# The expert down product in four 32-column groups, with y rows stored as quarter rows

**Profiler page.** One profiled execution on the slowest core, in us unless ns is written; L12 is line 12 of the kernel. 1 busy time (PEld: TensorE's weight loads), 2 busy tenths in 40 slices (PEclk: granted clock), 3 DMA queues, 4 the chain that ended last, 5 costly groups with the idle time before them and its releaser, 6 DMA issues. The chain is left out here.

```text
span 1810.0 us, 25239 instructions
## 1 busy us (share of the span) xinstructions
PE 1710.1 (94%) x9860; PEld 1305.6 (72%) x9860; DVE 643.6 (36%) x1085; ACT 322.4 (18%) x599; POOL 428.6 (24%) x597
## 2 busy tenths in 40 slices
PE   7999999988869999998999899999999999999957
PEld 6887775547659999887844357778787777878733
DVE  1471003437446664261433843221222222122207
ACT  0010002535521212313001111111111111111111
POOL 3100000220033342000000134434444443443200
PEclk8999998999989999999999889999999999999979
DMA  6576424002020000324231628999999999999647
GB/s 211 188 232 211 151 80 170 12 15 68 24 70 9 28 13 1 95 78 146 87 145 48 279 77 299 364 354 363 374 366 358 363 359 356 358 362 357 246 162 307
DMA packets 108108, 352.27 MB, mean 195 GB/s; under 512 B 17205, under 2 KB 38797, under 8 KB 88956
## 3 DMA queue, kind: packets, MB, share of 16 engines
q1 hardware_dynamic: 87860, 303.48, 46.3%
q0 software_dynamic: 20176, 47.80, 7.5%
HBM read 333.49 MB, written 34.06 MB: 203 GB/s over the span
## 5 line engine op out<-in xcount | busy, mean ns | idle before, releaser
L2263 PE MATMUL PS<-w_gu,moe_xt 128*96 128x128 f32 x2048 | 384.0, 274 | 0.0
L2262 PE MATMUL PS<-moe_xt,w_gu 128*128 128x96 f32 x1920 | 348.3, 263 | 3.5 <-DVE moe_xt L2374 3.5
L2262 PEld LDWEIGHTS PS<-moe_xt,w_gu 128*128 128x128 f32 x1920 | 291.3, 192 | 21.5 <-issue 21.5
L2263 PEld LDWEIGHTS PS<-w_gu,moe_xt 128*96 128x96 f32 x2048 | 255.0, 166 | 0.0
L348 PE MATMUL PS<-XT,in_w 128*128 128x260 f32 x1024 | 230.8, 387 | 5.1 <-PEq L2577 5.1
L2274 PE MATMUL PS<-w_d,moe_ht 128*96 128x512 f32 x512 | 230.4, 593 | 0.4 <-issue 0.4
L348 PEld LDWEIGHTS PS<-XT,in_w 128*128 128x128 f32 x1024 | 195.5, 192 | 39.1 <-issue 9.3
L2181 POOL DMA_INDIRECT rows<-scratch_h,gather_index x180 | 183.9, 1022 | 91.0 <-POOL gather_index L2174 51.5
L2274 PEld LDWEIGHTS PS<-w_d,moe_ht 128*96 128x96 f32 x512 | 78.7, 164 | 103.0 <-issue 103.0
L2380 DVE TENSOR_TENSOR moe_h<-moe_sg,PS 96x128 f32<-96x128 f32 x64 | 18.1, 283 | 349.4 <-ACT moe_sgt L2328 349.4
L2186 POOL DMA_INDIRECT scratch_expert_rows<-moe_y,moe_scol x64 | 61.0, 953 | 294.5 <-DVE moe_xt L2374 168.9
(11 more groups left out here) (446 smaller groups left out, 2052.5 us busy)
## 6 DMA issues: line engine op xcount, KB each, us to landing
w_gu<-in_w_exp_gate SPq DMA_DIRECT2D x64, 1024.0 KB
w_gu<-in_w_exp_up SPq DMA_DIRECT2D x64, 1024.0 KB
w_d<-in_w_exp_down SPq DMA_DIRECT2D x64, 1024.0 KB, 6.5
in_w<-in_w_in SPq DMA_DIRECT2D x16, 1024.0 KB, 6.6
fin_row<-scratch_expert_rows SPq DMA_DIRECT2D x16, 1024.0 KB, 20.4
OT<-in_cache_sb_k SPq DMA_DIRECT2D x24, 256.0 KB, 3.8
OT<-in_cache_sb_v SPq DMA_DIRECT2D x24, 256.0 KB, 3.0
in_q_spread<-scratch_q POOLq DMA_DIRECT2D x16, 256.0 KB, 5.1
```

What stands on the lines that cost most here:

```text
L2262: nc.tensor.matmul(col_major, WG[w][:, j, k, P:2 * P], xt[b][:, k, :], start=first, stop=False)
L2263: nc.tensor.matmul(row_major, xt[b][:, k, :], WG[w][:, j, k, 0:P], start=False, stop=False)
```

**Timings so far.**

| what | value |
|---|---|
| median of 3 runs | 1812.0 us (1811.71 to 1813.2) |
| the profiled execution, span of its instructions | 1810.0 us, 25239 instructions |
| mean granted TensorE clock over the span | 0.974 of full speed |
| TensorE matmul busy | 1710.1 us (94%) |
| GpSimd busy | 428.6 us (24%) |
| ScalarE busy | 322.4 us (18%) |
| DMA over the span | 352.27 MB, mean 195 GB/s |

**Task.**

```python
D_MODEL, N_EXPERTS, TOP_K, D_EXPERT = 1024, 64, 8, 256      # all float32
def expert_block(args):                 # the tokens of one expert
    tok, e = args
    xb = x_pad[tok]
    h = jax.nn.silu(xb @ w_exp_gate[e]) * (xb @ w_exp_up[e])
    return h @ w_exp_down[e]
...
routed = sum over a token's 8 experts of weight * its row of expert_block
y = layer_norm(DN_ALPHA * h + routed + shared)
```

**Modification.** The stationary operand of the down product becomes 32 slots (128x32). Four products, one for each quarter of the 1024 output columns, write to the four 32-partition groups of PSUM; three such rounds r cover the 96 slots. The result is 128 partitions x 768 columns: partition 32q+j holds, for round r, quarter q of slot 32r+j. ScalarE copies that in one instruction, and three scatters write quarter rows of 1 KB to the scratch, seen as rows of 256. The scatter indices (yslots) are made from the same transposed table as the gather's, four times the row plus the quarter; one table transpose is dropped. Semaphore counts of the y stores are multiplied by 3. The overflow blocks are changed in the same way (not shown).

```diff
@@ phase_route, table() of TensorE and the copies of VectorE
-                nc.tensor.transpose(g.PS[0:CAP, 1, 0:NE], tabr, g.ident[0:NE, 0:NE])
...
-            V.tensor_copy(g.slots[0:CAP, :], g.PS[0:CAP, 1, 0:NE])
             link(V.tensor_copy(g.gslots[:, :, :], g.PS[:, 1, P:P + XG * P].rearrange("p (q b) -> p q b", b=P)[:, :, 0:NE]))
+            link(V.tensor_scalar(g.yslots[:, :, :], g.gslots[:, :, :], 4.0, g.quarter[:, 0:1], ALU.mult, ALU.add))
...
@@ phase_moe
-        yy = [sb(f"y{i}", [CAP, D]) for i in range(2)]
-
-        scol = [ctx.enter_context(nc.sbuf_tensor(f"moe_scol{i}", [P, 1], I32)) for i in range(2)]
+        yy = [sb(f"y{i}", [P, XG * DQ]) for i in range(2)]
+
+        scol = [ctx.enter_context(nc.sbuf_tensor(f"moe_scol{i}", [P, XG], I32)) for i in range(2)]
...
-        rows_of = lambda b: g.PS[0:CAP, 5:7, :] if b else g.PS[0:CAP, 0:2, :]
+        y_quarters = g.y_dram.rearrange("s (a c) -> (s a) c", a=4)
+
+        rows_of = lambda b: g.PS[:, 5 * b:5 * b + 2, :].rearrange("p b n -> p (b n)")[:, 0:XG * DQ]
...
             def scatter(b, sem):
-                pool.indirect_dma_start(out=g.y_dram, out_offset=bass.IndirectOffsetOnAxis(ap=scol[b][0:CAP, :], axis=0),
-                                        in_=yy[b][:, :], in_offset=None,
-                                        bounds_check=T * TOPK - 1, oob_is_err=False).then_inc(sem, 16)
+
+                for r in range(XG):
+                    pool.indirect_dma_start(out=y_quarters, out_offset=bass.IndirectOffsetOnAxis(ap=scol[b][:, r:r + 1], axis=0),
+                                            in_=yy[b][:, r * DQ:(r + 1) * DQ], in_offset=None,
+                                            bounds_check=4 * T * TOPK - 1, oob_is_err=False).then_inc(sem, 16)
...
-            sidx = lambda b, c: (scol[b][0:CAP, :], g.slots[0:CAP, c])
+            sidx = lambda b, c: (scol[b][:, :], g.yslots[:, :, c].rearrange("p q o -> p (q o)"))
...
             def down_products(b, w):
+
                 for j in (1, 0):
-                    for h in range(2):
-                        ins = nc.tensor.matmul(rows_of(b)[:, h, :], ht[b][:, j, :], WD[w][:, j, h * 512:(h + 1) * 512], start=j == 1, stop=j == 0)
+                    for r in range(XG):
+                        for q in range(4):
+                            ins = nc.tensor.matmul(rows_of(b)[32 * q:32 * q + 32, r * DQ:(r + 1) * DQ], ht[b][:, j, 32 * r:32 * r + 32],
+                                                   WD[w][:, j, q * DQ:(q + 1) * DQ], start=j == 1 and r != 1, stop=j == 0 and r != 0)
                 return ins
...
             def rows_copy(b):
-                return nc.scalar.activation(yy[b][:, :].rearrange("p (b n) -> p b n", b=2), rows_of(b), ACT.Copy)
+                return nc.scalar.activation(yy[b][:, :], rows_of(b), ACT.Copy)
...
-                    act.wait_ge(s_y[u % 2], i * 16 * NW // 2 + 16 * (u // 2))
+                    act.wait_ge(s_y[u % 2], i * 16 * XG * NW // 2 + 16 * XG * (u // 2))
```

More of the change, by code:

```diff
@@ L2110, in _ @@
                     link(ins)
+            V.tensor_scalar(g.otok[:, :, :], g.otok[:, :, :], 4.0, None, ALU.mult)
             V.tensor_copy(g.over[0:1, 64:65], inc[0:1, NE - 1:NE])
@@ L2131, in phase_moe @@
         xt = [sb(f"xt{i}", [P, KC, CAP]) for i in range(2)]
-        free, orow, otok = sb("over_free", [NOV, CAP]), sb("over_row", [P, 1]), sb("over_token", [P, XG])
+        free, orow, otok = sb("over_free", [NOV, CAP]), sb("over_row", [P, XG]), sb("over_token", [P, XG])
         sg, hh = [sb(f"sg{i}", [CAP, P]) for i in range(2)], [sb(f"h{i}", [CAP, P]) for i in range(2)]
         sgt, ht = [sb(f"sgt{i}", [P, CAP]) for i in range(2)], [sb(f"ht{i}", [P, 2, CAP]) for i in range(2)]
-        yy = [sb(f"y{i}", [CAP, D]) for i in range(2)]
-        scol = [ctx.enter_context(nc.sbuf_tensor(f"moe_scol{i}", [P, 1], I32)) for i in range(2)]
+        yy = [sb(f"y{i}", [P, XG * DQ]) for i in range(2)]
+        scol = [ctx.enter_context(nc.sbuf_tensor(f"moe_scol{i}", [P, XG], I32)) for i in range(2)]
         hrow = g.XT[:, :, :].rearrange("p k t -> p (k t)")[:, 0:NT * D].rearrange("p (t d) -> p t d", d=D)
@@ L2201, in step @@
                 if not isinstance(i, int) or i * NW + u >= 2:
-                    pool.wait_ge(s_y[u % 2], i * 16 * NW // 2 + 16 * (u // 2))
+                    pool.wait_ge(s_y[u % 2], i * 16 * XG * NW // 2 + 16 * XG * (u // 2))
                 indices(*sidx(u % 2, col(i, u)), i * 2 * NW + NW + 2 * u + 3 if not last else (i + 1) * NW + NE - NW + u + 1)
@@ L2219, in _ @@
             for b in range(2):
-                pool.wait_ge(s_y[b], 16 * NE // 2)
+                pool.wait_ge(s_y[b], 16 * XG * NE // 2)
             total = pool.value_load(g.over[0:1, NE:NE + 1], min_val=0, max_val=NOV)
             with pool.If(total > 0):
-                pool.memset(free[:, :], float(NONE)).then_inc(s["o_clear"], 1)
+                pool.memset(free[:, :], float(4 * NONE)).then_inc(s["o_clear"], 1)
                 pool.wait_ge(s["o_clear"], 1)
@@ L2236, in _ @@
                         with nc.allow_non_contiguous_dma(reason="slots of one overflow block"):
-                            pool.dma_start(orow[0:CAP, :], g.slot_dram[bass.ds(i * CAP, CAP), :]).then_inc(s["o_rows"], 16)
                             for a in range(4):
-                                pool.dma_start(otok[32 * a:32 * a + 32, :], g.tok_dram[bass.ds(i * CAP, CAP), :].rearrange("(q j) o -> j (q o)", j=32)).then_inc(s["o_rows"], 16)
-                        pool.wait_ge(s["o_rows"], i * 80 + 80)
+                                for dst, dram in ((orow, g.slot_dram), (otok, g.tok_dram)):
+                                    pool.dma_start(dst[32 * a:32 * a + 32, :], dram[bass.ds(i * CAP, CAP), :].rearrange("(q j) o -> j (q o)", j=32)).then_inc(s["o_rows"], 16)
+                        pool.wait_ge(s["o_rows"], i * 128 + 128)
                         pool.sem_inc(s["icol_seen"], 1)
-                        pool.tensor_tensor(otok[:, :], otok[:, :], g.quarter[:, 0:1].to_broadcast([P, XG]), ALU.add).then_inc(s["o_quarter"], 1)
-                        pool.wait_ge(s["o_quarter"], i + 1)
+                        for v in (orow, otok):
+                            pool.tensor_tensor(v[:, :], v[:, :], g.quarter[:, 0:1].to_broadcast([P, XG]), ALU.add).then_inc(s["o_quarter"], 1)
+                        pool.wait_ge(s["o_quarter"], i * 2 + 2)
                         pool.sem_inc(s["icol_seen"], 1)
@@ L2246, in _ @@
                         gather(0, s["o_gathered"])
-                        indices(scol[0][0:CAP, :], orow[0:CAP, :], i * 2 + 2 * NE + 2)
+                        indices(scol[0][:, :], orow[:, :], i * 2 + 2 * NE + 2)
                         pool.wait_ge(s["o_yc"], i + 2)
@@ L2250, in _ @@
                         scatter(0, s["o_stored"])
-                        pool.wait_ge(s["o_stored"], i * 16 + 16)
+                        pool.wait_ge(s["o_stored"], i * 16 * XG + 16 * XG)
                         pool.sem_inc(s["o_free"], 1)
@@ L2360, in _ @@
             for b in range(2):
-                act.wait_ge(s_y[b], 16 * NE // 2)
+                act.wait_ge(s_y[b], 16 * XG * NE // 2)
             with act.If(total > 0):
@@ L2601, in build @@
         g.wk = sb("wk", [P, 5, TOPK])
-        g.slots, g.gslots, g.over = sb("slots", [P, NE], I32), sb("gather_slots", [P, XG, NE], I32), sb("over", [1, NE + 1], I32)
+        g.yslots, g.gslots, g.over = (sb(n, sh, I32) for n, sh in (("scatter_slots", [P, XG, NE]), ("gather_slots", [P, XG, NE]), ("over", [1, NE + 1])))
         g.didx, g.otok, g.otok4, g.quarter = sb("over_index", [P, 5, TOPK], I32), sb("over_rows", [P, 5, TOPK]), sb("over_tokens", [P, 5]), sb("quarter", [P, 1])
```

**Effect.** Change in run time: -1.6%.

The kernel takes 1783.1 us (median of 4 runs, 1781.2 to 1787.1) against 1812.6 us before (4 runs, one more than in the table above); the ratio is 0.984, 95% interval 0.9826 to 0.9854. That is faster by 1.6%, about 29 us. The mean granted TensorE clock was 0.97 to 0.98 in every run of this document.

What follows compares the result with a forecast made beforehand. DMA was taken to set most of the gain: TensorE's 0.7 us per expert (42 us) was cut to 0.3 us, 19 us over some 60 experts, taken as 20 us. Forecast 1791 us, range 1768 to 1818.

Steps and rivals of the forecast that it cites:

- TensorE bounds the loop: Expert loop: one expert takes 10.23 us, TensorE running from the end of one product into the next.
- Four groups run at once; 12 steps of 0.215 us, 2.58 us: Down product: one 256-column step serves four 32-column groups, so 2.58 us instead of 3.44 us; four at once not shown.
- 0.15 us for entering and leaving the grouped mode: TensorE in the expert loop: estimated allowance per expert for the grouped mode, leaving 0.7 us of gain.
- the saved 0.86 us: Down product on TensorE: time removed per expert, 3.44 us to 2.58 us, before the 0.15 us allowance.
- DMA stops the gain at 9.9 us per expert: Expert loop: DMA share can rise only from 96% to 99%, so 0.3 us less per expert, 19 us over some 60.
- Two more scatters fit into GpSimd's waits: GpSimd in the expert loop: two added scatters per expert, about 0.96 us each, fit into its waits.
- the sum: Whole kernel: 0.7 us per expert on TensorE, cut by DMA to 0.3 us; 20 us gain taken.
- The way to the other side, quarter rows at twice the DMA time per byte: DMA queues in the loop: need 10.5 us per expert, kernel about 1831 us; slower overall had chance 0.24.
- the prediction's TensorE term: Expert loop: gain if TensorE alone decided, 0.7 us per expert, 42 us over some 60 experts.

**Why the prediction was right in direction and range, and where its size was off.**

The main cause of the measured 29 us: the down product holds TensorE for 2.73 us per expert in place of 3.44, in a loop that TensorE paces without a gap: 0.57 us less in each step, 36 us over 64 experts, of which a longer way out of the loop gave 7 us back. With the old product alone put back into the changed kernel, the time went from 1783.1 to 1817.5 us, and the loop took the 658 us that it took before the change, against 622 us with the grouped product.

- *TensorE bounds the loop.* Right. It was busy in all 120 us of the windows read in the loop after the change, and the step followed its product: 9.66 us with a product of 2.73 us, 10.23 us with the old one of 3.44 us, 11.58 us when another order of the small products made it 4.65 us.
- *Four groups run at once; 12 steps of 0.215 us, 2.58 us.* Right: 48 records, by estimate 10.3 us of work one after the other, went through in 2.73 us. It rested on pairs seen elsewhere in the kernel, and it depends on the order: with a group's three rounds next to each other the same products took 4.65 us and the kernel 1903.7 us. The Trainium skill ("TensorEngine Tiling (Array Packing)", Key Properties) says that different tiles can load weights and multiply in parallel; the 2.73 us agree.
- *0.15 us for entering and leaving the grouped mode.* Too small by half. Of the saved 0.86 us, 0.15 us went inside the product (2.73 against 2.58) and 0.14 us into the rest of TensorE's step (6.93 against 6.79), so 0.57 us were left and not 0.7. No row stood behind the 0.15 us. The 0.14 us belong to the grouped mode: the rest of the step took 6.93 us with the small products in either order, and 6.79 us again with the old product put back. In the trace the loss lies at the edges of the product. Before the change, weights were loaded ahead of the work that needed them: those of the down product from 1399.94 us for a start at 1400.02, those of the transpose behind it from 1403.03 us for a start at 1403.46 (L2274 is the down product before the change and the transpose after it):

```profile
1399.94 0.25 PEld L2274 LDWEIGHTS PS<-w_d,moe_ht 128*96 128x96 f32 x2
1403.03 0.14 PEld L2269 LDWEIGHTS PS<-ident,moe_h 96*128 96x128 f32 x1 [0.27 <-issue]
```

  After it, the load and the work start together at both edges, at 1404.79 and at 1407.52 us:

```profile
1404.79 2.31 PEld L2281 LDWEIGHTS PS<-w_d,moe_ht 128*32 128x32 f32 x48
1407.52 0.14 PEld L2274 LDWEIGHTS PS<-ident,moe_h 96*128 96x128 f32 x1 [0.41 <-issue]
```

  The last four records of the product start at 1407.19 us, so the transpose follows them after 0.33 us, where four records follow four after 0.216 us inside the product. The Trainium skill ("TensorEngine Tiling (Array Packing)", Key Properties) says that a change of the tiling mode drains TensorE; the 0.29 us and their place fit that, but no run here parts a drain from other costs at the edges of the product.
- *DMA stops the gain at 9.9 us per expert, because its busy share was 96% and could rise to 99%; so most of the gain is set by DMA.* This is the step that failed. The step went to 9.66 us with a share of 100% and no wait for weights, and with half of the product and two of three gathers left out DMA moved 414 GB/s at a share of 102%, 15% above the 361 GB/s of before. The share counts how long packets are under way, and that time per byte was not fixed: the queue of the weights spent 82.1 / 92.02 = 0.89% of 300 us per MB before, 84.5 / 97.72 = 0.86% after, and 89.4 / 109.70 = 0.81% in the run at 414 GB/s. So the share was no measure of the bytes still to be had.
- *Two more scatters fit into GpSimd's waits.* Right, with almost nothing left. After the change GpSimd waits for no other engine in the loop. Its waits from 1110 to 1650 us:

```profile
POOL rows L2183 <- POOL gather_index L2176: 49.3, 56, 0.9
POOL scratch_expert_rows L2190 <- issue: 47.8, 125, 1.1
POOL scratch_expert_rows L2190 <- POOL moe_scol L2176: 42.1, 43, 1.0
POOL rows L2183 <- issue: 35.9, 111, 1.0
```

  All four releasers are GpSimd itself or its issue; before, from 1110 to 1690 us, it stood 231 us waiting for VectorE and ScalarE:

```profile
POOL scratch_expert_rows L2186 <- DVE moe_xt L2374: 168.9, 40, 4.5
POOL scratch_expert_rows L2186 <- ACT moe_y L2331: 62.4, 16, 4.3
```

  A scatter now leaves 4 to 5 us after its copy, where it left after 0.9. It falls behind in the first steps (5.4 us at the 4th expert) and makes up little after them (3.8 us at the 49th), so by estimate GpSimd's own step is only some 0.03 us shorter than TensorE's. With half of the down product left out the step stayed at 9.64 us; with two of the three gathers gone too it fell to 8.4 us. So in the changed kernel GpSimd stands right behind TensorE's 9.66 us.
- *Not in the sum: the way out of the loop.* The final stage loads its first rows 19.1 us after the last copy, not 12.0: 7.1 us back. The last experts' rows leave in three scatters each and land 2.2 us later, and GpSimd's closing drain takes 7.00 us in place of 2.26. The kernel with the new store and the old product shows the cost of the way out by itself: it took 18.2 us there, and the kernel was 5.7 us slower than before the change. Why the drain grew stays open; with two of the three gathers left out as well as half of the product it took 4.54 us.
- *The way to the other side, quarter rows at twice the DMA time per byte.* It did not come: the queue of the gathers and scatters together took 0.90% of the engines' time per MB against 0.85%.

So errors in the sum partly met. Without the DMA limit the prediction's TensorE term would have given 42 us; the measured cost of the mode leaves 36 us, and the way out takes 7 us of them. The limit took off 23 us that DMA did not take; the larger cost of the mode (6 us) and the way out (7 us), which the sum lacked, took off 13 us. That the time came as near as it did is in part luck. The predicted gain was 20 us by the sum (the last line, 1791, makes it 21), the measured one 29 us.

**What to carry to other kernels.**

In a loop where one engine has no gap, price the change on that engine first; a DMA share near 100% is a reason to look for waits on transfers, not yet a limit. Small column-group products gain when neighbours in the program go to different groups, so put the group index innermost. Count what the change adds to the queue engines against their time per step: here two more scatters per expert used up all of GpSimd's waits. With half of the product left out, the kernel gained 19 us, almost all of them at the two ends of the loop; with two of three gathers left out as well, it gained 81 us.

**What the runs showed of the hardware.**

- Four 128x32 float32 products run at once at nearly full speed: 48 records of 256 columns in 2.73 us, 3.8 times as fast as one after the other at 0.215 us each (an estimate, half of the 0.43 us of a record of 512 columns).
- Their order matters: with the three products of a column group next to each other, the same records took 4.65 us.
- Going into the four groups and back cost 0.29 us per expert, and the weights behind either edge were not loaded ahead.
- An indirect DMA cost GpSimd about the same with two sizes of pieces: 0.96 us for 96 rows of 4 KB, 1.00 us for 128 rows of 1 KB, with 0.30 us between two in a row.
- A DMA share of 100% stood beside 383 GB/s, and 102% beside 414 GB/s, with landings of a down weight at 7.3 and 18.7 us; the landing told more of the queue than the share.
- A drain instruction at the end of GpSimd's part of the stage took 2.26 us with one scatter per expert and 7.00 us with three; the final stage stood behind it.
